# Largest group's experts token-stationary, gate and up in one 512-column product, the token's gate applied at the product

## The chip, the cores and the metric

The kernel runs on one core of a Trainium2 chip. The metric is the device time of one execution in microseconds (us). TensorE (PE) multiplies, ScalarE (ACT) and VectorE (DVE) work elementwise, GpSimd (POOL) does a few side jobs, and SyncE (SP) issues the loads. PE results land in PSUM (`PB`, four banks of 512 columns, and `Y`, four more), everything else is in SBUF.

## What is computed

Two blocks of two layers each over 256 tokens of width 1024. Each layer of the first block ends in a mixture of experts, which is where the change is:

```python
probs_g = softmax(xf @ w_group + b_group)             # 4 groups, top-1 group per token
in_group = logits of the 4 experts of that group      # top-2 experts inside it
gates = p_top * w_top, scattered to (T, 16)
h = silu(einsum('td,edf->tef', xf, w_gate)) * einsum('td,edf->tef', xf, w_up)   # D 1024, f 256
y = einsum('tef,efd->td', h * gates[:, :, None], w_down)
```

The second block has four dense gated networks (SwiGLU, width 2816) with the same inner shape, `(silu(h @ w_gate) * (h @ w_up)) @ w_down`, and attention, gating and convolution layers between them.

## The kernel before

All matrices are fp32. A product is made of three: each operand is split into a high part (`HI`, `XTH`, `HH`, an fp32r copy made by ACT) and a rest (`LO`, `XTL`, `HL`, a subtraction made by DVE), and `split_product` (L389 to L391) issues high*high, high*low and low*high. Weights come in **units** of 128x2048 values (1 MB): the gate matrix of one expert or 256-column chunk is one unit, up is one, down is one. SP loads a unit into a raw buffer (six of them during the experts), ACT writes its high part in two halves of 1024 columns, DVE its low part in two halves, and `w_split` counts the units that are split. The split parts have a ring of only three slots (`RING`), so a unit can be split only when PE has finished (`w_used`) the unit three before it.

Every engine has its own hand-written program, in `moe(layer)`. The four groups are sorted by size. The experts c = 0 to 3 of the largest group are run over all 256 tokens (**dense** experts below, "layer" is 0 or 1); the groups 1 to 3 are run on gathered tokens (c = 4 to 15, 12 experts), at most 128, 85 and 64 of them. What each step is:

- Router: `L719` makes the logits, DVE chooses and builds the one-hot selection `SEL` (`sel_ready`) and the gates in `SM` (`gt_ready`).
- Gather: PE multiplies the tokens by `SEL` for the eight 128-row pieces k (`L748`), ACT scales each out of PSUM (`gather_scaled`, L1383, three banks in turn), and between pieces 3 and 4 ACT splits unit gate0. Behind piece 7 it splits up0 and gate1. DVE splits gate0, then waits for `gw_full` (the slot gates, `L762`), copies these (`slot_gates`, L2183), then splits up0 and gate1.
- Gates of the dense experts: PE turns them (`L755`, two transposes), DVE copies them (`L2178`), POOL writes them to DRAM and reads them back broadcast over the 128 partitions into `GB` (`gates`, L2694 and L2697).
- Dense expert c: `cols_T(0)` and `cols_T(1)` hold 128 columns of the gate (then up) matrix in PE and stream the 256 tokens, 48 matmuls of 256 columns each, result with the hidden feature on the partitions. ACT makes silu (L1396), DVE the product (L2148, 128x512) and the multiplication by `GB` (`weigh`, L2159), ACT and DVE split the result into `HH` and `HL` (L1405, L1824), and PE runs the down product of c-1 behind the columns of c: `rows`, 24 matmuls of 512 columns.
- Gathered expert c: `gathered_cols` (L649 to L651), 24 matmuls of 256 columns for gate and as many for up, with the gathered tokens stationary. DVE applies the slot's gate as a scalar (L2152), PE turns the result in the middle of the next gate product (L672; for c = 5 to 7 also `SEL`, L678), ACT and DVE split it. `gather_high(p)` and `gather_low(p)` split the gathered tokens of group p; p = 1, 2 after c = 1, 2, and p = 3 after c = 5.
- POOL's `norm` (L2685, L2686) starts when `w_used` shows that the columns of c = 1 are done.

The networks of the second block run a different form (`ffn`): `pair` holds 128 tokens in PE and streams gate and up side by side, 512 columns, 48 matmuls in all. Four transposes of 128x128 (`turned`, L586) bring the result to the layout that `rows` wants; in the steady state they sit in the middle of `rows`.

Of the kernel before, what the change touches and what calls it, by code (L numbers as in the profile page):

```python
# [55 lines left out]
def build_kernel(nc, a, out):  # L56

    with ExitStack() as ctx:
# [55 lines left out]
        gate_dram = nc.dram_tensor("gate_scratch", (2, 4, S), F32, kind="Internal").ap()  # L114
# [209 lines left out]
        GB = ar(0, 4, S)  # L324
# [38 lines left out]
        def _(pe):  # L363
# [188 lines left out]

            def ffn(chunks):
                adjacent = n.v % RING != 0

                def pair(banks, spread, i=0, first=False, mid=None):

                    if first:
                        pe.wait_ge(s["w_split"], n.v + 2)
                    else:  # L560
                        pe.wait_ge(s["w_first"], n.next("wf") + i)
                        if mid is not None:
                            pe.wait_ge(s["w_split"], n.v + 1)
                    slots = slice(0, RING, 2) if spread else slice(n.v % RING, n.v % RING + 2)
                    n.v += 2
                    for k in range(KC):
                        if first:
                            fresh(k)
                        if k == KC // 2 and not first:
                            pe.wait_ge(s["w_split"], n.v + i * RING)  # L570
                            if mid is not None:
                                mid()
                        w = slice(k * UC, (k + 1) * UC)
                        for t in range(NT):
                            x = slice(t * P, (t + 1) * P)
                            mm = split_product(banks[t], XTH[:, k, x], XTL[:, k, x], HI[:, slots, w], LO[:, slots, w],
                                               k == 0, k == KC - 1)
                        if k == KC // 2 - 1:
                            mm.then_inc(s["w_half"], 1)
                    mm.then_inc(s["w_used"], 2)  # L580
# [124 lines left out]
            def moe(layer):  # L705
# [46 lines left out]
                gather(range(5))  # L752
                pe.wait_ge(s["gt_ready"], layer + 1)
                for t in range(NT):
# [1993 lines left out]
```

## Time and profile before

| | us |
|---|---|
| median of 3 runs | 1722.77 |
| lowest and highest | 1722.10, 1723.63 |
| the profiled execution | 1723.93 |
| its span, first to last instruction | 1722.2 |
| PE busy in it | 1670.1 (97%) |
| DVE busy | 1069.7 (62%) |
| ACT busy | 896.4 (52%) |
| mean granted TensorE clock | 0.996 |

PE is busy nearly all the time, so the time is the length of PE's programme plus its waits. Times "at" a number are us from the span's start. A row of the timeline gives start, duration, engine, line and operation; the idle time before it and what released it stand in brackets. Since matmuls overlap in the pipeline, the pitch (start to start) counts, not the duration of one.

### The profile page before, as it was taken

How to read it: one execution, taken by the hardware profiler on the slowest of the kernel's cores; microseconds unless marked ns; L12 is line 12 of the kernel's file. 1: busy time of each engine (PE TensorE's matmuls, PEld its weight loads, DVE VectorE, ACT ScalarE, POOL GpSimd, SP SyncE). 2: the span in 40 equal slices, each digit the busy share in tenths (PEclk: the TensorE clock that was granted, in tenths of full speed). 3: DMA queues.
4: the chain of work that ended last, by engine and by line, in shares of the span. 5: the costliest groups of instructions: out<-in, count | busy, mean ns of one | idle time of the engine just before them, and what ended most of it. 6: DMA issues, size and time to landing. Idle time of an engine off the chain costs nothing.

```text
span 1722.2 us, 24981 instructions
## 1 busy us (share of the span) xinstructions
PE 1670.1 (97%) x9821; PEld 1451.5 (84%) x9821; DVE 1069.7 (62%) x1410; ACT 896.4 (52%) x1273; POOL 82.1 (5%) x127
## 2 busy tenths in 40 slices
PE   8999999999989999999999999999999999999998
PEld 8998899878968998878887987888888888988886
DVE  7766577878556768875555466555555556665554
ACT  6555446765554457754445566444544445354443
POOL 8000020003000200000000000000000000000000
PEclk9999899999999999999999999999999999999999
DMA  8540767974304879755655334565555655545652
GB/s 265 158 147 25 237 217 251 339 265 156 115 1 152 273 234 334 269 174 171 196 188 169 114 111 163 177 197 186 179 174 192 190 175 171 191 161 176 205 180 89
DMA packets 236919, 317.13 MB, mean 184 GB/s; under 512 B 5609, under 2 KB 210752, under 8 KB 236832
## 3 DMA queue, kind: packets, MB, share of 16 engines
q1 hardware_dynamic: 234256, 309.09, 54.7%
q0 software_dynamic: 2576, 6.83, 1.5%
q8 instruction: 61, 1.00, 0.2%
q14 instruction: 26, 0.21, 0.0%
HBM read 314.84 MB, written 1.06 MB: 183 GB/s over the span
## 4 chain that ended last, share of the span: by engine, by line
PE 86%; DVE 7%; ACT 4%; issue 2%; DMA 1%; DVEq 0%; SPq 0%; ACTq 0%
PE PB L389 16%; PE PB L391 16%; PE PB L390 16%; PE Y L389 7%; PE Y L391 7%; PE Y L390 7%; PE PB L649 2%; DVE LO L1804 2%; PE PB L651 2%; PE PB L650 2%; ACT HI L1189 1%; PE Y L862 1%; PE PB L586 1%; PE PB L748 1%; DVE ST L1883 1%
## 5 line engine op out<-in xcount | busy, mean ns | idle before, releaser
L1804 DVE TENSOR_TENSOR LO<-RAW,HI 128x1024 fp32r<-128x1024 f32 (+3 forms) x322 | 375.4, 1211 | 135.4 <-ACT HI L1189 134.8
L1189 ACT ACTIVATE HI<-RAW 128x1024 fp32r<-128x1024 f32 (+3 forms) x322 | 313.3, 1024 | 78.0 <-PE Y L391 33.3
L389 PE MATMUL PB<-HI,XTH 128*128 128x512 f32 (+2 forms) x848 | 309.1, 365 | 2.2 <-DVE XTL L1853 1.5
L391 PE MATMUL PB<-HI,XTL 128*128 128x512 f32 (+2 forms) x848 | 307.8, 363 | 0.0
L390 PE MATMUL PB<-LO,XTH 128*128 128x512 f32 (+2 forms) x848 | 307.7, 363 | 0.0
L1989 DVE TENSOR_TENSOR LO<-RAW,HI 128x1024 fp32r<-128x1024 f32 x166 | 196.8, 1222 | 117.0 <-ACT HI L1321 97.9
L389 PE MATMUL PB<-XTH,HI 128*128 128x256 f32 x720 | 205.9, 286 | 5.2 <-DVE XTL L1824 2.2
L390 PE MATMUL PB<-XTL,HI 128*128 128x256 f32 x720 | 203.7, 283 | 0.0
L391 PE MATMUL PB<-XTH,LO 128*128 128x256 f32 x720 | 203.6, 283 | 0.0
L389 PEld LDWEIGHTS PB<-HI,XTH 128*128 128x128 f32 x848 | 160.0, 189 | 28.2 <-DVE XTL L1853 1.7
L391 PEld LDWEIGHTS PB<-HI,XTL 128*128 128x128 f32 x848 | 160.0, 189 | 25.0
L390 PEld LDWEIGHTS PB<-LO,XTH 128*128 128x128 f32 x848 | 160.0, 189 | 24.8
L389 PE MATMUL Y<-HI,HH 128*128 128x512 f32 x384 | 153.6, 400 | 1.1 <-DVE HL L1824 1.1
L391 PE MATMUL Y<-HI,HL 128*128 128x512 f32 x384 | 150.1, 391 | 0.0
L390 PE MATMUL Y<-LO,HH 128*128 128x512 f32 x384 | 149.8, 390 | 0.0
L389 PEld LDWEIGHTS PB<-XTH,HI 128*128 128x128 f32 x720 | 138.0, 192 | 7.7 <-DVE XTL L1824 2.6
L1321 ACT ACTIVATE HI<-RAW 128x1024 fp32r<-128x1024 f32 x83 | 84.0, 1051 | 110.2 <-PE PB L391 106.1
L390 PEld LDWEIGHTS PB<-XTL,HI 128*128 128x128 f32 x720 | 138.1, 192 | 0.4 <-issue 0.2
L391 PEld LDWEIGHTS PB<-XTH,LO 128*128 128x128 f32 x720 | 138.0, 192 | 0.0
L1804 DVE TENSOR_TENSOR LO<-AR,HI 128x1024 fp32r<-128x1024 f32 x96 | 121.0, 1310 | 1.6 <-ACT HI L1189 1.6
L1824 DVE TENSOR_TENSOR HL<-PB,HH 128x512 fp32r<-128x512 f32 (+3 forms) x64 | 36.1, 564 | 133.2 <-ACT HH L1341 93.8
L1189 ACT ACTIVATE HI<-AR 128x1024 fp32r<-128x1024 f32 x96 | 96.2, 1053 | 33.3 <-PE PB L391 23.0
(454 smaller groups left out, 2812.3 us busy)
## 6 DMA issues: line engine op xcount, KB each, us to landing
RAW<-in_ffn_pre_w_gate SPq DMA_DIRECT2D x22, 1024.0 KB, 5.4
RAW<-in_ffn_pre_w_up SPq DMA_DIRECT2D x22, 1024.0 KB, 7.3
RAW<-in_ffn_pre_w_down SPq DMA_DIRECT2D x22, 1024.0 KB, 4.9
RAW<-in_ffn_post_w_gate SPq DMA_DIRECT2D x22, 1024.0 KB, 5.4
RAW<-in_ffn_post_w_up SPq DMA_DIRECT2D x22, 1024.0 KB, 7.3
RAW<-in_ffn_post_w_down SPq DMA_DIRECT2D x22, 1024.0 KB, 4.9
AR<-in_w_gate SPq DMA_DIRECT2D x18, 1024.0 KB, 6.6
RAW<-in_w_down SPq DMA_DIRECT2D x18, 1024.0 KB, 5.5
```

What stands on the lines that cost most here:

```text
L389: pe.matmul(out_ap, ah, bh, start=start, stop=False)
L390: pe.matmul(out_ap, ah, bl, start=False, stop=False)
L391: return pe.matmul(out_ap, al, bh, start=False, stop=stop)
L586: mm = pe.transpose(PB[:, 2, j * S + t * P:j * S + (t + 1) * P], HT[:, t * UC + j * P:t * UC + (j + 1) * P], IDENT[:, :])
L649: pe.matmul(o, xh[:, k, :], HI[:, slot, w], start=k == 0, stop=False)
L650: pe.matmul(o, xh[:, k, :], LO[:, slot, w], start=False, stop=False)
L651: mm = pe.matmul(o, xl[:, k, :], HI[:, slot, w], start=False, stop=k == KC - 1)
L1189: act.activation(HI[:, slot, half], raw[:, half], ACT.Copy).then_inc(s["w_hi"], 1)
L1321: act.activation(HI[:, u % RING, 0:UNIT // 2], raw[:, 0:UNIT // 2], ACT.Copy).then_inc(s["w_hi"], 1)
L1804: ins = dve.tensor_tensor(LO[:, slot, c], raw_of(n.u)[0][:, c], HI[:, slot, c].bitcast(F32), ALU.subtract)
L1824: return dve.tensor_tensor(lo, src, hi.bitcast(F32), ALU.subtract)
L1989: ins = dve.tensor_tensor(LO[:, u % RING, c], raw_of(u)[0][:, c], HI[:, u % RING, c].bitcast(F32), ALU.subtract)
```

## The change

For the dense experts `cols_T` is replaced by the form of `ffn`: `pair` (moved out of `ffn` unchanged, as `first_halves`, `second_halves` and `low` are), one chain of 48 matmuls of 512 columns with the tokens stationary, the four transposes, and the down product. The token is then on the partitions, so that its gate is a scalar that DVE applies in the product itself. The two gate transposes on PE, the copy on DVE, POOL's three DMAs and the four `weigh` per layer go. The slot gates go to `Y` instead of `PB` bank 3. `gather_high(3)` and `gather_low(3)` move from behind c = 5 to behind c = 3. The diff, without the moved functions:

```diff
-                gather(range(5))
+                gather(range(KC))
                 pe.wait_ge(s["gt_ready"], layer + 1)
-                for t in range(NT):
-                    mm = pe.transpose(Y[0:4, 1, t * P:(t + 1) * P], SM[:, 64 + t * 16:68 + t * 16], IDENT[:, :])
-                mm.then_inc(s["rt_full"], 1)
-                gather(range(5, KC))
                 pe.wait_ge(s["xg_f"], x0 + KC - 1)
                 for p in range(1, 4):
                     for t in range(NT):
-                        mm = pe.matmul(PB[0:CAPS[p], 3, 4 * p:4 * p + 4], SEL[:, t, OFFS[p]:OFFS[p] + CAPS[p]],
+                        mm = pe.matmul(Y[0:CAPS[p], 1, 512 + 4 * p:516 + 4 * p], SEL[:, t, OFFS[p]:OFFS[p] + CAPS[p]],
                                        F1[:, t, :], start=t == 0, stop=t == 1)
                 mm.then_inc(s["gw_full"], 1)
-                for c in range(EXPERTS + 1):
-                    if 0 < c <= 4:
-                        pe.wait_ge(s["h_mul"], n.next("hm"))
-                    if c < 4:
-                        claim(0)
-                        cols_T(0, new=c == 0)
-                        if c == 0:
-                            read(1)
-                        cols_T(1)
-                    elif c < EXPERTS:
+                spread = n.v % RING != 0
+                def turned(c):
+                    for j in range(2):
+                        for t in range(NT):
+                            mm = pe.transpose(PB[:, 1, j * S + t * P:j * S + (t + 1) * P],
+                                              HT[:, t * UC + j * P:t * UC + (j + 1) * P], IDENT[:, :])
+                    mm.then_inc(s["ht_full"], 1)
+                def first_turned():
+                    pe.wait_ge(s["first_h"], n.next("fh", 2))
+                    turned(0)
+                def next_turned(c):
+                    def middle(q):
+                        if q == 2:
+                            read(0)
+                            read(2)
+                            turned(c)
+                    return middle
+                read(1)
+                read(3)
+                pair([PB[:, 1, :], PB[:, 3, :]], spread, first=True)
+                for c in range(1, 4):
+                    claim(0)
+                    claim(2)
+                    pair([PB[:, 0, :], PB[:, 2, :]], not spread, mid=first_turned if c == 1 else None)
+                    if c == 1:
+                        yclaim(0)
+                        yclaim(1)
+                        if layer == 0:
+                            pe.wait_ge(s["mk_done"], 1)
+                        pe.wait_ge(s["gw_sb"], layer + 1)
+                    pe.wait_ge(s["h_lo"], n.next("h"))
+                    rows(HH, HL, 0, c == 1, False, quarter=next_turned(c))
+                n.next("wf")
+                for c in range(4, EXPERTS + 1):
+                    if c < EXPERTS:
...
                         gathered_cols(0, c // 4, mid if c > 4 else None)
+                        pe.wait_ge(s["h_lo"], n.next("h"))
                         if c > 4:
-                            pe.wait_ge(s["h_lo"], n.next("h"))
                             if c < 8:
                                 pe.wait_ge(s["st_ready"], n.at("st") + c - 4)
                         gathered_cols(1, c // 4)
...
-                        pe.wait_ge(s["gt_sb"], layer + 1)
-                    if 0 < c <= 4:
-                        pe.wait_ge(s["h_lo"], n.next("h"))
-                        rows(HH, HL, 0, c == 1, False)
-                    elif c > 4:
-                        if c == 5:
-                            pe.wait_ge(s["gw_sb"], layer + 1)
+                    if c == 4:
+                        rows(HH, HL, 0, False, False)
+                    else:
                         gathered_rows(c - 1)
...
+                def dense(c):
+                    first_halves(1 if c == 0 else 2)
+                    n.v += 2
+                    act.wait_ge(s["w_used"], n.v)
+                    swapped = spread if c == 0 else not spread
+                    g = slice(UC, 2 * UC) if swapped else slice(0, UC)
+                    for t in range(NT):
+                        act.activation(SG[:, t * UC:(t + 1) * UC], PB[:, ((1, 3) if c == 0 else (0, 2))[t], g], ACT.Silu)\
+                            .then_inc(s["sg_done"], 1)
+                    second_halves(1 if c == 0 else 2)
                     if c:
-                        act.wait_ge(s["h_mul"], n.at("hm") + c)
-                    if c < 4:
-                        act.activation(SG[:, :], PB[:, 0, :], ACT.Silu).then_inc(p_free[0], 1)
-                    else:
-                        act.activation(SG[0:cap, 0:UC], PB[0:cap, 0, 0:UC], ACT.Silu).then_inc(p_free[0], 1)
+                        used()
+                        hidden(c)
                     split()
+                    if c == 0:
+                        hidden(0)
                 def hidden(c):
                     cap = CAPS[c // 4]
+                    act.wait_ge(s["ht_full"], n.next("htf"))
                     if c < 4:
-                        act.wait_ge(s["h_gb"], n.next("hg"))
-                        act.activation(HH[:, :, :], HT[:, :], ACT.Copy).then_inc(s["h_hi"], 1)
...
+                spread = n.v % RING != 0
+                for c in range(4):
+                    dense(c)
+                    if c:
+                        gather_high(c)
...
-                    if c in (1, 2):
-                        gather_high(c)
-                    if c == 5:
-                        gather_high(3)
...
-                def weigh(c):
-                    dve.wait_ge(s["gb_first" if c < 2 else "gb_in"], 16 * (layer + 1))
-                    ht = HT[:, :].rearrange("p (j t) -> p j t", j=2)
-                    dve.tensor_tensor(ht, ht, bc(GB[:, c, :].unsqueeze(1), 2, S), ALU.mult).then_inc(s["h_gb"], 1)
+                    dve.scalar_tensor_tensor(out=HT[0:cap, 0:UC], in0=SG[0:cap, 0:UC],
+                                             scalar=GW[0:cap, c // 4 - 1, c % 4:c % 4 + 1], in1=PB[0:cap, 1, 0:UC],
+                                             op0=ALU.mult, op1=ALU.mult).then_inc(s["h_mul"], 1)
+                def dense(c):
+                    low(0, 1 if c == 0 else 2)
+                    n.v += 2
+                    swapped = spread if c == 0 else not spread
+                    up = slice(0, UC) if swapped else slice(UC, 2 * UC)
+                    if c == 0:
+                        dve.wait_ge(s["gt_ready"], layer + 1)
+                    for t in range(NT):
+                        dve.wait_ge(s["sg_done"], n.next("sg"))
+                        b, h = ((1, 3) if c == 0 else (0, 2))[t], slice(t * UC, (t + 1) * UC)
+                        dve.scalar_tensor_tensor(out=HT[:, h], in0=PB[:, b, up], scalar=SM[:, 64 + 16 * t + c:65 + 16 * t + c],
+                                                 in1=SG[:, h], op0=ALU.mult, op1=ALU.mult)\
+                            .then_inc(s["first_h"] if c == 0 else p_free[b], 1)
+                    low(1, 1 if c == 0 else 2)
+                    if c:
+                        used()
+                        hidden(c)
+                    split()
+                    if c == 0:
+                        hidden(0)
...
-                        rest(HL[:, :, :], HT[:, :], HH[:, :, :]).then_inc(s["h_lo"], 1)
+                        rest(HL[:, :, :], PB[:, 1, :], HH[:, :, :]).then_inc(s["h_lo"], 1)
...
-                dve.wait_ge(s["rt_full"], 3 * layer + 3)
-                dve.tensor_copy(SM[0:4, 384:640], Y[0:4, 1, 0:S]).then_inc(s["gt_sb"], 1)
...
-                        ins = dve.tensor_copy(GW[0:CAPS[p], p - 1, :], PB[0:CAPS[p], 3, 4 * p:4 * p + 4])
+                        ins = dve.tensor_copy(GW[0:CAPS[p], p - 1, :], Y[0:CAPS[p], 1, 512 + 4 * p:516 + 4 * p])
...
+                spread = n.v % RING != 0
+                for c in range(4):
+                    dense(c)
+                    if c:
+                        gather_low(c)
...
-            def gates(layer):
-                pool.wait_ge(s["gt_sb"], layer + 1)
-                pool.dma_start(gate_dram[layer], SM[0:4, 384:640]).then_inc(s["gt_out"], 16)
-                pool.wait_ge(s["gt_out"], 16 * (layer + 1))
-                for lo, hi, name in ((0, 2, "gb_first"), (2, 4, "gb_in")):
-                    pool.dma_start(GB[:, lo:hi, :].rearrange("p e t -> p (e t)"),
-                                   gate_dram[layer, lo:hi].rearrange("e t -> (e t)").partition_broadcast(P))\
-                        .then_inc(s[name], 16)
```

PE at the start of the dense experts of layer 0, before: the last gather pieces, the slot gates, and the first unit. `w_split` here asks for gate0 alone.

```order
L755 MATMUL Y<-IDENT,SM 4x128 [waits gt_ready]
L755 MATMUL Y<-IDENT,SM 4x128
L748 MATMUL PB<-AR,XN 128x277 [waits xg_f]
...
L762 MATMUL PB<-SM,AR 128x4 [waits xg_f]
L762 MATMUL PB<-SM,AR 128x4
L762 MATMUL PB<-SM,AR 85x4 x2
L762 MATMUL PB<-SM,AR 64x4 x2
L389 MATMUL PB<-XTH,HI 128x256 [waits p_free0,w_split]
L390 MATMUL PB<-XTL,HI 128x256
L391 MATMUL PB<-XTH,LO 128x256
```

The same place now (`w_split` asks for two units, gate0 and up0):

```order
L746 MATMUL PB<-AR,XN 128x277 [waits xg_f]
L746 MATMUL PB<-AR,XN 128x277
L756 MATMUL Y<-SM,AR 128x4 [waits xg_f,gt_ready]
L756 MATMUL Y<-SM,AR 128x4
L756 MATMUL Y<-SM,AR 85x4 x2
L756 MATMUL Y<-SM,AR 64x4 x2
L387 MATMUL PB<-HI,XTH 128x512 [waits w_split,p_free0,p_free3,p_free1]
L388 MATMUL PB<-LO,XTH 128x512
L389 MATMUL PB<-HI,XTL 128x512
```

The transposes are gone, and the first matmul has moved behind the split of a second unit, while what stands ahead of it is otherwise the same.

DVE at the same place, before:

```order
L2178 COPY SM<-Y 4x256 [waits rt_full]
L1804 TENSOR_TENSOR LO<-AR,HI 128x1024 [waits w_hi] x2
L2183 COPY SM<-PB 128x4 [waits gw_full]
L2183 COPY SM<-PB 85x4
L2183 COPY SM<-PB 64x4
L1804 TENSOR_TENSOR LO<-AR,HI 128x1024 [waits w_hi] x4
```

and now:

```order
L1829 TENSOR_TENSOR LO<-AR,HI 128x1024 [waits w_hi] x2
L2216 COPY SM<-Y 128x4 [waits gw_full]
L2216 COPY SM<-Y 85x4
L2216 COPY SM<-Y 64x4
L1829 TENSOR_TENSOR LO<-AR,HI 128x1024 [waits w_hi] x4
```

Only the copy of the turned gates has gone; up0 (the first two of the four subtractions) still stands behind the slot gates.

ACT in the columns of c = 6, before (`L1388` is `gather_high(3)`, `L1435` the turned selection, `L1408` the high part of the hidden values of c = 5):

```order
L1189 ACTIVATE HI<-AR 128x1024 [waits w_used,raw_in4]
L1189 ACTIVATE HI<-AR 128x1024
L1388 ACTIVATE XTH<-AR 128x512 [waits xg_f]
L1435 ACTIVATE XTH<-PB 85x256 [waits ht_full]
L1408 ACTIVATE HH<-PB 128x2x128 [waits ht_full]
L1398 ACTIVATE HID<-PB 128x256 [waits h_mul,w_used]
```

and now:

```order
L1204 ACTIVATE HI<-AR 128x1024 [waits w_used,raw_in4]
L1204 ACTIVATE HI<-AR 128x1024
L1469 ACTIVATE XTH<-PB 85x256 [waits ht_full]
L1437 ACTIVATE HH<-PB 128x2x128 [waits ht_full]
L1410 ACTIVATE HID<-PB 128x256 [waits h_mul,w_used]
```

`gather_high(3)` no longer stands between the split of a unit and the two operations that PE waits for here.

## Rows read from the trace of the kernel before

**Rows 1.** The page: busy time, share and instructions of each engine.
```profile
PE 1670.1 (97%) x9821; PEld 1451.5 (84%) x9821; DVE 1069.7 (62%) x1410; ACT 896.4 (52%) x1273; POOL 82.1 (5%) x127
```
**Rows 2.** Busy time by stage: stretch, length, engines, then clock, DMA share, GB/s.
```profile
201.97:266.33 64.36, 63.05 (x458) 59.80 (x457) 45.32 (x40) 28.86 (x33) 14.01 (x8) 1.00 0.70 223
552.16:616.53 64.37, 63.05 (x458) 59.78 (x457) 45.21 (x40) 28.87 (x33) 13.99 (x8) 1.00 0.79 263
883.35:900.14 16.79, 16.79 (x77) 13.91 (x76) 8.65 (x9) 7.24 (x9) 0.00 (x0) 1.00 0.60 193
883.35:894.23 10.88, 10.88 (x49) 9.01 (x48) 5.42 (x5) 4.50 (x5) 0.00 (x0) 1.00 0.80 265
232.37:243.88 11.51, 11.51 (x97) 11.51 (x96) 11.51 (x8) 5.99 (x7) 7.06 (x4) 1.00 0.58 186
```
**Rows 3.** Timeline of PE, layer 0: the two waits inside the dense experts.
```profile
214.52 0.39 PE L389 MATMUL PB<-XTH,HI 128*128 128x256 f32 x1 [0.78 <-DVE HID L2148]
226.82 0.47 PE L389 MATMUL Y<-HI,HH 128*128 128x512 f32 x1 [0.53 <-DVE HL L1824]
```
**Rows 4.** Timeline of PE in a network of block two: four transposes inside `rows`.
```profile
896.95 0.60 PE L586 MATMUL PB<-IDENT,HID 128*128 128x128 f32 x4
897.31 0.48 PE L389 MATMUL Y<-HI,HH 128*128 128x512 f32 x1
```
**Rows 5.** Timeline of layer 0's start of the dense experts: PE, then ACT, then DVE.
```profile
201.97 0.39 PE L389 MATMUL PB<-XTH,HI 128*128 128x256 f32 x1
...
201.10 0.58 ACT L1383 ACTIVATE AR<-PB,PV 128x277 f32<-128x277 f32 x1 [0.35 <-PE PB L748]
201.58 3.90 ACT L1189 ACTIVATE HI<-AR 128x1024 fp32r<-128x1024 f32 x4
...
198.42 2.36 DVE L1804 TENSOR_TENSOR LO<-AR,HI 128x1024 fp32r<-128x1024 f32 x2
202.66 4.63 DVE L1804 TENSOR_TENSOR LO<-AR,HI 128x1024 fp32r<-128x1024 f32 x4 [0.29 <-ACT HI L1189]
```
**Rows 6.** Timeline of the same place in layer 1: PE's first column matmul, DVE's split of up0.
```profile
552.16 0.38 PE L389 MATMUL PB<-XTH,HI 128*128 128x256 f32 x1
552.86 4.64 DVE L1804 TENSOR_TENSOR LO<-AR,HI 128x1024 fp32r<-128x1024 f32 x4 [0.30 <-ACT HI L1189]
```
**Rows 7.** Timeline of a network's second `pair`: PE waits for a split by DVE.
```profile
763.64 1.22 DVE L1989 TENSOR_TENSOR LO<-RAW,HI 128x1024 fp32r<-128x1024 f32 x1
...
765.12 0.47 PE L389 MATMUL PB<-HI,XTH 128*128 128x512 f32 x1 [0.70 <-DVE LO L1989]
```
**Rows 8.** Timeline of expert c = 6, layer 0: ACT, DVE, PE.
```profile
288.89 0.62 ACT L1388 ACTIVATE XTH<-AR 128x512 fp32r<-128x512 f32 x1
...
290.15 0.42 DVE L1824 TENSOR_TENSOR HL<-PB,HH 128x256 fp32r<-128x256 f32 x1 [2.05 <-PE PB L651]
...
290.63 0.39 PE L649 MATMUL PB<-HI,CTH 128*128 128x256 f32 x1 [0.49 <-DVE HL L1824]
```
**Rows 9.** Timeline of DVE beside POOL's `norm`, layer 0; POOL's first row last.
```profile
226.68 0.69 DVE L2148 TENSOR_TENSOR HID<-HID,PB 128x512 f32<-128x512 f32 x1
229.33 6.80 DVE L1804 TENSOR_TENSOR LO<-AR,HI 128x1024 fp32r<-128x1024 f32 x2
...
226.44 2.42 POOL L2685 TENSOR_TENSOR X<-XN,LNGB 128x1024 f32<-128x1024 f32 x1 [20.75 <-issue]
```
**Rows 10.** Stages, as in Rows 2: where the clock fell, and a thin stretch without a fall.
```profile
175.00:180.00 5.00, 5.00 (x20) 4.43 (x21) 2.70 (x14) 0.21 (x1) 0.00 (x0) 0.52 0.01 2
180.00:185.00 5.00, 5.00 (x24) 5.00 (x25) 3.92 (x25) 1.49 (x2) 0.00 (x0) 0.50 0.17 34
185.00:190.00 5.00, 5.00 (x42) 5.00 (x41) 2.59 (x17) 0.60 (x1) 0.00 (x0) 0.95 1.07 352
392.00:395.00 3.00, 1.21 (x7) 0.74 (x7) 2.86 (x8) 1.30 (x2) 0.00 (x0) 1.00 0.00 0
395.00:398.00 3.00, 1.60 (x15) 1.36 (x13) 2.45 (x6) 2.07 (x5) 0.00 (x0) 1.00 0.00 0
```

More of the change, by code:

```diff
@@ L551, in mem_outputs, with pair @@
                 mm.then_inc(s["ao_full"], 1)
+            def pair(banks, spread, i=0, first=False, mid=None):
+                if first:
+                    pe.wait_ge(s["w_split"], n.v + 2)
+                else:
+                    pe.wait_ge(s["w_first"], n.next("wf") + i)
+                    if mid is not None:
+                        pe.wait_ge(s["w_split"], n.v + 1)
+                slots = slice(0, RING, 2) if spread else slice(n.v % RING, n.v % RING + 2)
+                n.v += 2
+                for k in range(KC):
+                    if first:
+                        fresh(k)
+                    if k == KC // 2 and not first:
+                        pe.wait_ge(s["w_split"], n.v + i * RING)
+                        if mid is not None:
+                            mid()
+                    w = slice(k * UC, (k + 1) * UC)
+                    for t in range(NT):
+                        x = slice(t * P, (t + 1) * P)
+                        mm = split_product(banks[t], XTH[:, k, x], XTL[:, k, x], HI[:, slots, w], LO[:, slots, w],
+                                           k == 0, k == KC - 1)
+                    if k == KC // 2 - 1:
+                        mm.then_inc(s["w_half"], 1)
+                mm.then_inc(s["w_used"], 2)
@@ L2054, in router @@
             def router(layer):
[L2056 removed]
+                dve.wait_ge(s["rt_full"], 2 * layer + 1)
                 dve.wait_ge(s["rb_in"], 16 * 4)
@@ L2144, in product @@
                     used()
-                    if n.at("hh") and c <= 4:
-                        dve.wait_ge(s["h_lo"], n.at("hh"))
-                    if c < 4:
-                        dve.tensor_tensor(HT[:, :], SG[:, :], PB[:, 1, :], ALU.mult).then_inc(s["h_mul"], 1)
-                        dve.wait_ge(s["h_mul"], n.next("hm"))
-                    else:
-                        n.next("hm")
-                        dve.scalar_tensor_tensor(out=HT[0:cap, 0:UC], in0=SG[0:cap, 0:UC],
-                                                 scalar=GW[0:cap, c // 4 - 1, c % 4:c % 4 + 1], in1=PB[0:cap, 1, 0:UC],
-                                                 op0=ALU.mult, op1=ALU.mult).then_inc(s["h_mul"], 1)
@@ L2191, in moe @@
                 split(2)
-                for c in range(EXPERTS):
+                spread = n.v % RING != 0
[3 more added lines that the diff above has]
+                        gather_low(c)
+                for c in range(4, EXPERTS):
                     used()
                     split()
-                    if c == 1:
-                        weigh(0)
-                        hidden(0)
                     product(c)
-                    if 0 < c < 4:
-                        weigh(c)
                     split()
-                    if c:
-                        used()
-                        if c < 4:
-                            hidden(c)
-                        if c % 4 == 0 and c > 4:
-                            group_low(c // 4 - 1)
-                        if 4 <= c < EXPERTS - 1:
-                            hidden(c)
-                        if c < EXPERTS - 1:
-                            split()
-                    if c in (1, 2):
-                        gather_low(c)
-                    if c == 5:
-                        gather_low(3)
+                    used()
+                    if c % 4 == 0 and c > 4:
+                        group_low(c // 4 - 1)
+                    if c < EXPERTS - 1:
+                        hidden(c)
+                        split()
                 hidden(EXPERTS - 1)
```

110 lines of the change are left out of this document (39 added, 71 removed).

## The prediction

> **What bounds the kernel now.** I read the page first: PE is busy 97% of the span [rows 1], so an edit counts if it shortens PE's own stream or one of its waits; DVE (62%) and ACT (52%) matter only where PE waits for them. Then the stages: the dense experts take 64.36 us in layer 0 and 64.37 us in layer 1, PE busy 63.05 us of each at full clock [rows 2]. That stretch runs from the first column matmul to the first matmul of c = 4. Its waits are two: 0.78 us for the product of c = 0, which opens the columns of c = 1, and 0.53 us for the low part of its hidden values [rows 3]. In the steady state PE does not wait, and `weigh`, the DRAM round trip and POOL's DMAs end no wait of PE's at all. So taking the broadcast away is worth nothing by itself; what is left is the shape of PE's stream and its start.
>
> **The dense stretch, new form.** The new form already runs in the same trace, in the networks of block two: one period (48 column matmuls, 24 down matmuls, four transposes) is 16.79 us, the 48 matmuls of 512 columns in it 10.88 us [rows 2]. Before, an expert's 96 matmuls of 256 columns take 11.51 us [rows 2], so the wide form saves 0.63 us per expert. The four transposes give most of it back: they hold PE for 0.36 us [rows 4], and the period less its 72 matmuls at 10.88/48 = 0.2267 us leaves 16.79 - 16.32 = 0.47 us for them with the slower matmuls behind. Per layer the new stretch has four column products, three down products (c = 3's stands behind c = 4's columns, before and after) and four transpositions: three periods and one more column product with transposes, 3 x 16.79 + 10.88 + 0.47 = 61.72 us. Before: 64.36 and 64.37. That is -2.64 and -2.65 us, with the two waits of [rows 3] in it: the first column product writes banks 1 and 3 and the next 0 and 2, so c = 1 need not wait for c = 0's product, and the hidden values of c = 0 are due only at the end of c = 1's columns.
>
> The Trainium skill's page "TensorE: Matmul & The Clock Gate", section "Back-to-back issue gap", gives N/2.4 + 2.5 ns at full clock; an estimate from it is 10.48 us for 96 matmuls of 256 columns and 10.36 us for 48 of 512, a gain of 0.12 us instead of 0.63. By that the transposes would cost more than the form saves and the eight experts would come out 4 us worse than my sum; both of this trace's fp32r pitches lie above the page's, the narrow one by more, and the rows decide.
>
> **The start of the stretch.** The old first product needs gate0 only and starts at 201.97 [rows 5]. The new one streams gate and up together and waits for both units. Where is up0 then? ACT scales gather piece 7 at 201.10, and only behind it, at 201.58, begins the high part of up0; DVE's low part is the first two of four subtractions from 202.66 [rows 5]. Two take 2.36 us (the row at 198.42), so up0 is ready at 205.02. PE follows a subtraction by DVE after 0.26 us (763.64 + 1.22 = 764.86 to 765.12 [rows 7]): start at 205.28 instead of 201.97, **+3.31 us**. In layer 1 the same: 552.86 + 2.36 + 0.26 = 555.48 against 552.16 [rows 6], +3.32 us. Nothing covers it: PE has no other work there. Does the change move the chain ahead? The removed copy stood on DVE ahead of gate0, which waits for ACT anyway; up0 waits for ACT, whose piece 7 waits for PE, whose piece 7 waits for a bank that ACT frees only behind the split of gate0. The two gate transposes (bounded by 0.36 us, the four of [rows 4]) fell into that slack. So 0 to 0.4 us per layer may come off; I take 0.
>
> **The other edits.** Moving `gather_high(3)` (0.62 us of ACT at 288.89) out of the columns of c = 6 lets the turned selection and the hidden values go earlier, and the 0.49 us that PE waits for them [rows 8] goes almost entirely; layer 1 has the same. I take -0.5 us per layer; bounds 0 and -0.6. In its new place it stands on ACT between the split of down3 and the silu of c = 4, which needs 24 column matmuls first (about 2.9 us), while the split and it take about 3.3 us from the same start: cost 0, at most 0.4 us. The product with the gate as a scalar is two DVE operations reading PSUM instead of one and a `weigh`; DVE gets less to do. The high parts of the next units are now made in halves, the second ones behind the silu. The transposes in the middle of a down product need the products 2.7 us after the columns end; in block two the same order keeps up without a wait [rows 2]. What differs here is POOL's `norm`: beside it a subtraction with both inputs in SBUF takes 3.4 us instead of 1.18 [rows 9, 5], a product reading PSUM 0.69 us as ever [rows 9]. In the new order the two second halves of gate2 and up2 fall there: about 4 us after the columns of c = 1 plus 4.4 us more, against 11.3 us until the second half of c = 2's columns asks for them (5.9 of down product, 5.4 of columns). Covered; if the products were slowed too (0.9 to about 2.6 us), the transposes would wait some 0.5 us per layer. Loads: SP's issues follow the splits, at most a few us later, with six buffers; ACT's waits in this part of the trace are for PE, none for a load.
>
> **The sum.** Per layer -2.64 + 3.31 - 0.5 = +0.17 us, both layers +0.3 us. The profiled execution is 1723.93 us, 1.16 us above the median, so it would be 1724.2, and against the median of 1722.77 I forecast **1723.1 us**. Bounds per layer: start +2.9 to +3.6, PE's slack at c = 6 0 to -0.6, POOL 0 to +0.5, silu of c = 4 0 to +0.4. That makes -0.3 to +1.9 us per layer, 1722 to 1726.5 in all, nearer the low end since the late items have cover.
>
> **Rivals.** (a) *The clock falls in the hole* (slower). PE would do nothing for 3.3 us behind matmuls of 4 columns. The trace has a fall: the clock is at 0.52 and 0.50 of full (1.2 GHz) from 175 to 185, in the thin router stretch of layer 0 [rows 10]; at half clock PE issued 24 matmuls in 5 us, 42 at nearly full [rows 10]. Some 10 us at half thus cost 10 x (42 - 24)/42 = 4.3 us if they fall on the first column product. Once: 1723.1 + 4.3 = 1727.4; in both layers 1731.7. Against it: from 392 to 398 PE was busy 2.81 of 6 us, on transposes mostly, and the clock stayed at 1.00 [rows 10], as it did in layer 1's router. It decides as soon as one fall lasts over some 7 us. The skill's page on TensorE, section "HAM oscillation", speaks against the change here: idle gaps in PE bring the clock down and should be closed. By that rule rival (a) is the outcome; the rows are divided. I give it 0.16.
> (b) *The hole is not there, or small* (faster). Should up0 be ready sooner than I read, say 1 us after the old start, the layers give -2.64 + 1.0 - 0.5 each: -4.3 us, 1718.5. The order of ACT and DVE is unchanged there, so only an error in my chain allows it: 0.07.
> (c) *POOL or ACT is late* at the bounds above: +1 to +3 us, 1725. 0.12.
> The forecast itself, the gain eaten by the start: 0.65.
>
> **Range and chances.** 0.65 + 0.12 reach to 1726.5 and one fall of the clock to 1727.4; the rest of (a) and most of (b) stay out. Range 1721.4 to 1727.5. A measurement tells 0.2%, 3.4 us: faster (below 1719.3) 0.07; slower (above 1726.2) 0.16, nearly all of it (a); same 0.77.
>
> **What would show it.** In the trace after: column products at a pitch of 0.227 us; the dense stretch from first column matmul to c = 4 at 61.7 us; an idle time of about 3 us ahead of the first, released by DVE's subtraction, in both layers; no wait at c = 1; the wait at c = 6 gone; transposes in `rows` without idle time. Granted clock 1.00 around 205 and 555, or (a) is right. The prediction is wrong if the idle time is under 2 us, if the stretch is over 63 us, or if the gathered experts (c = 4 to 15) get longer.

## The result, and the profile of the changed kernel

The changed kernel takes **1728.52 us** (median of 15 runs, 1725.33 to 1730.82), the kernel before 1723.63 us beside it (1719.20 to 1725.67): the ratio is **1.0028, 95% interval 1.0019 to 1.0037**. It is slower by some 5 us, where 1723.1 us was forecast, with 1727.5 as the upper end. The profiled execution took 1728.86 us.

The page's row of PE, then the dense stretch of each layer (stretch, length, engines, then granted clock, DMA share, GB/s), which answers to the first two rows of [rows 2]:
```profile
PE 1671.9 (97%) x9465; PEld 1438.1 (83%) x9465; DVE 1062.8 (62%) x1408; ACT 896.1 (52%) x1281; POOL 80.1 (5%) x121
```
```profile
203.92:267.39 63.47, 63.47 (x280) 52.35 (x281) 39.63 (x35) 25.55 (x34) 13.43 (x6) 0.97 0.57 189
557.26:621.77 64.51, 64.51 (x281) 53.17 (x282) 39.63 (x35) 25.56 (x34) 13.44 (x6) 0.96 0.67 222
```
PE is now busy in all of either stretch: the two waits of [rows 3] are gone. But the stretches run at a mean clock of 0.97 and 0.96, where before it was 1.00. The timeline of PE at the start, layer 0, shows why (start, us, engine, line, operation, tile, shape, count, idle time before and what ended it):
```profile
199.54 1.20 PE L756 MATMUL Y<-SM,AR 128*128 128x4 f32 x12
203.92 0.47 PE L387 MATMUL PB<-HI,XTH 128*128 128x512 f32 x1 [3.17 <-DVE LO L1829]
...
204.92 0.63 PE L387 MATMUL PB<-HI,XTH 128*128 128x512 f32 x1
205.34 0.63 PE L388 MATMUL PB<-LO,XTH 128*128 128x512 f32 x1
...
208.34 0.40 PE L387 MATMUL PB<-HI,XTH 128*128 128x512 f32 x1
208.58 0.39 PE L388 MATMUL PB<-LO,XTH 128*128 128x512 f32 x1
```
The last slot gates begin at 199.54 and the first pair at 203.92, after 3.17 us of nothing, released by DVE's low part as forecast. From the third on the matmuls come every 0.43 us instead of every 0.23 us, until 207.9 (in layer 1 from the first, 557.26, until 562.9). The windows of the same places, of the router, of the second layer's attention, and of a place in the second block:
```profile
175.00:180.00 5.00, 5.00 (x29) 4.54 (x28) 3.59 (x18) 0.41 (x2) 0.00 (x0) 0.71 0.00 2
180.00:185.00 5.00, 5.00 (x29) 5.00 (x29) 4.34 (x28) 1.49 (x2) 0.00 (x0) 0.61 0.41 102
200.00:205.00 5.00, 1.83 (x14) 1.54 (x14) 3.99 (x7) 4.11 (x5) 0.00 (x0) 0.94 0.98 293
205.00:210.00 5.00, 5.00 (x18) 3.96 (x17) 0.93 (x1) 0.00 (x0) 0.00 (x0) 0.72 0.92 333
480.00:485.00 5.00, 4.11 (x16) 3.34 (x16) 3.06 (x8) 2.13 (x6) 0.00 (x0) 0.66 0.00 0
555.00:560.00 5.00, 2.74 (x7) 2.22 (x8) 4.27 (x4) 2.45 (x3) 0.00 (x0) 0.60 1.06 380
560.00:565.00 5.00, 5.00 (x18) 4.01 (x17) 0.00 (x0) 0.00 (x0) 0.00 (x0) 0.72 1.10 358
565.00:570.00 5.00, 5.00 (x24) 4.14 (x23) 1.23 (x1) 1.06 (x1) 0.00 (x0) 1.00 0.98 347
1440.00:1445.00 5.00, 5.00 (x31) 5.00 (x31) 4.52 (x9) 3.18 (x5) 0.00 (x0) 0.66 0.01 3
```
Behind the idle time of either layer the clock falls from its upper level (2.4 GHz) to the lower (1.2 GHz; 0.60 and 0.72 are means over windows that hold both). It fell in the attention of layer 1 and near 1440 us too, where it stayed at 1.00 in the kernel before, and less than before in the router [rows 10]. The places where PE waits, for the whole program (engine, tile, line, releaser: us in all, times, longest):
```profile
PE PB L387 <- DVE LO L1829: 6.3, 2, 3.2
...
PE PB L647 <- DVE HL L1849: 2.0, 4, 0.6
```
The first is the new hole, once per layer. The second is the gathered experts' wait for hidden values; in the kernel before the same view has six of them:
```profile
PE PB L649 <- DVE HL L1824: 3.0, 6, 0.6
```
The two of c = 6 [rows 8] are gone.

**Where the 4.9 us of span went** (1722.2 to 1727.1), between the two profiled executions. In the old kernel the first column matmul comes 1.07 us behind the start of the slot gates, in either layer:
```profile
200.90 1.14 PE L762 MATMUL PB<-SM,AR 128*128 128x4 f32 x12
201.97 0.39 PE L389 MATMUL PB<-XTH,HI 128*128 128x256 f32 x1
```
Now it comes 4.38 us behind it. Layer 0: the start +3.31, the stretch 63.47 - 64.36 = -0.89, c = 6 -0.5. Layer 1: +3.31, 64.51 - 64.37 = +0.14, -0.5. The router's shorter fall -1.4, the fall in the attention +1.3, the one near 1440 us +1.0 (PE's wait at 1435.31 in the old kernel comes 4.31 us later now, the one at 1530.16 comes 5.29 us later). Sum +5.8; smaller shifts take 0.9 us of it back, 0.4 in the gathered experts of layer 1 and 0.4 behind 1535 us.

### The profile page after: what moved, and what is told of

Its sections match the earlier page's. It is cut to its first block, busy times and chain, and to the rows that moved or that the text cites. A ratio compares the mean times of both kernels' runs of the same rounds, so it can differ in the third digit from the quotient of the medians.

```text
span 1727.1 us, 24240 instructions
## 1 busy us (share of the span) xinstructions
PE 1671.9 (97%) x9465; PEld 1438.1 (83%) x9465; DVE 1062.8 (62%) x1408; ACT 896.1 (52%) x1281; POOL 80.1 (5%) x121
## 4 chain that ended last, share of the span: by engine, by line
PE 87%; DVE 7%; ACT 4%; issue 1%; DMA 1%; DVEq 0%; SPq 0%; ACTq 0%
PE PB L387 17%; PE PB L389 16%; PE PB L388 16%; PE Y L387 7%; PE Y L389 7%; PE Y L388 7%; PE PB L647 2%; DVE LO L1829 2%; PE PB L648 2%; PE PB L649 2%; ACT HI L1204 1%; PE Y L877 1%; PE PB L584 1%; PE PB L746 1%; DVE ST L1908 1%
## 5 line engine op out<-in xcount | busy, mean ns | idle before, releaser
L1829 DVE TENSOR_TENSOR LO<-RAW,HI 128x1024 fp32r<-128x1024 f32 (+2 forms) x306 | 356.4, 1210 | 116.2 <-ACT HI L1204 115.2
L387 PE MATMUL PB<-HI,XTH 128*128 128x512 f32 (+2 forms) x976 | 361.2, 370 | 8.5 <-DVE LO L1829 6.3
L389 PE MATMUL PB<-HI,XTL 128*128 128x512 f32 (+2 forms) x976 | 359.3, 368 | 0.0
L388 PE MATMUL PB<-LO,XTH 128*128 128x512 f32 (+2 forms) x976 | 359.1, 368 | 0.0
L1204 ACT ACTIVATE HI<-RAW 128x1024 fp32r<-128x1024 f32 (+2 forms) x306 | 297.3, 1023 | 62.9 <-PE Y L389 33.3
L1333 ACT ACTIVATE HI<-RAW 128x1024 fp32r<-128x1024 f32 x91 | 92.5, 1052 | 132.1 <-PE PB L389 126.0
L387 PE MATMUL PB<-XTH,HI 128*128 128x256 f32 x464 | 133.4, 287 | 4.0 <-DVE XTL L1849 2.2
L389 PE MATMUL PB<-XTH,LO 128*128 128x256 f32 x464 | 132.0, 284 | 0.0
L388 PE MATMUL PB<-XTL,HI 128*128 128x256 f32 x464 | 131.9, 284 | 0.0
L387 PEld LDWEIGHTS PB<-XTH,HI 128*128 128x128 f32 x464 | 89.7, 193 | 6.3 <-DVE XTL L1849 2.6
L1339 ACT ACTIVATE HI<-RAW 128x1024 fp32r<-128x1024 f32 x91 | 92.0, 1057 | 0.0
```

The costliest lines, as they stand in the source:

```text
L387: pe.matmul(out_ap, ah, bh, start=start, stop=False)
L388: pe.matmul(out_ap, ah, bl, start=False, stop=False)
L389: return pe.matmul(out_ap, al, bh, start=False, stop=stop)
L1204: act.activation(HI[:, slot, half], raw[:, half], ACT.Copy).then_inc(s["w_hi"], 1)
L1333: act.activation(HI[:, u % RING, 0:UNIT // 2], raw[:, 0:UNIT // 2], ACT.Copy).then_inc(s["w_hi"], 1)
L1339: act.activation(HI[:, u % RING, c], raw_of(u)[0][:, c], ACT.Copy).then_inc(s["w_hi"], 1)
```

## The experiments

The kernel before ran beside each batch; all its medians lie between 1722.95 and 1724.17 us. **Theory A**, the rival (a) of the prediction: hole, gain and moved gather are as forecast, and what was added is the clock's fall behind the hole. **Theory B**: the column products with the token's gate, or what follows them, cost more than the sum had it.

**1. The hole filled.** The changed kernel, with 13 products that nobody reads in the idle time:
```diff
+                stay_awake(13)
                 read(1)
                 read(3)
                 pair([PB[:, 1, :], PB[:, 3, :]], spread, first=True)
```


> The changed kernel with 13 idle-run matmuls of 512 columns on PE (results unused, bank 0) between the slot gates and the first column product, in both layers. Nothing else differs; the first product still waits for two units. Theory A (the clock falls because PE stands still for 3.2 us, and that is what makes the change slower): the fillers take 13 x 0.227 = 2.95 us of the 3.2 us, the first column matmul stays where it is (3.3 us late), but the clock stays at 1.00 behind it; the first 72 column matmuls run at a pitch of 0.227 to 0.230 us instead of 0.251 and 0.265. The time falls by 1.7 + 2.7 = 4.4 us against the changed kernel, to 1724 us, level with before (within 1 us). Rival B (the clock falls for the thin work ahead of the hole, gather and slot gates, or the wide products are what is slower): the clock falls all the same and the time stays at 1728 us. Rival C (fillers delay the start): the first column matmul comes later than 3.5 us after the last slot gate, 1725 to 1726 us.

Measured: 1723.03 us, ratio 0.9998 (0.9988 to 1.0009). PE's timeline in layer 0:
```profile
200.54 3.24 PE L635 MATMUL PB<-CTH 128*128 128x512 f32 x13
203.79 0.47 PE L387 MATMUL PB<-HI,XTH 128*128 128x512 f32 x1
```
The pair starts as late as before (0.13 us earlier), but the matmuls come at 0.23 us at once, and the clock is 1.00 from 200 to 215 and from 555 to 570. Nothing but dead work was added, and the 5 us are gone, as theory A has it. The dense stretch of layer 0, 203.79 to 265.65, now takes 61.86 us. It also gives the time of the change without falls in the hole, which is that of the kernel before.

**2. Half the hole filled.** Six products instead of 13.
```diff
-                stay_awake(13)
+                stay_awake(6)
```

> The changed kernel with six instead of thirteen products of 512 columns between the last slot gates and the first pair, so that some 1.9 us of the 3.2 us of idle time are left. If the clock falls only with the whole hole, it is as with thirteen: pitch 0.227 us in the first column products, 1722 to 1724 us. If 1.9 us of idle time behind the slot gates bring it down too, the pitch is again above 0.25 and the time 1726 to 1729.

Measured: 1721.99 us, 0.9995 (0.9986 to 1.0005).
```profile
202.19 1.66 PE L635 MATMUL PB<-CTH 128*128 128x512 f32 x6
205.43 0.47 PE L387 MATMUL PB<-HI,XTH 128*128 128x512 f32 x1 [1.58 <-DVE LO L1830]
205.73 0.39 PE L388 MATMUL PB<-LO,XTH 128*128 128x512 f32 x1
```
1.58 us of idle time remain (1.9 were expected), and the clock stays at 1.00 behind it in both layers; none of the ten runs has a mean clock below 0.996, and none of the changed kernel's is above 0.994. So this hole need not be closed, only shortened.

**3. The hole in the kernel before**, without the new form:
```diff
                         claim(0)
+                        if c == 0:
+                            pe.wait_ge(s["w_split"], n.v + 2)
                         cols_T(0, new=c == 0)
```


> The kernel before, with one wait more: the first column product of each layer waits until the second unit is split too, as the changed kernel's does. Form of the products unchanged. Theory A: idle time of 3.2 us ahead of the first product in both layers, the clock falls there as in the changed kernel; 2 x 3.3 + 2 to 5 us for the clock: 1732 to 1735 us. Rival B (only the wide form loses the clock): the clock stays, 1723.6 + 6.6 = 1730.2 us.

Measured: 1734.25 us, 1.0075 (1.0061 to 1.0088), as theory A has it.
```profile
202.29 0.55 PE L389 MATMUL PB<-XTH,HI 128*128 128x256 f32 x1 [3.08 <-issue]
```
```profile
200.00:205.00 5.00, 2.71 (x13) 2.74 (x14) 4.46 (x4) 2.64 (x3) 1.10 (x2) 0.52 1.11 356
205.00:210.00 5.00, 5.00 (x36) 5.00 (x36) 0.00 (x0) 0.00 (x0) 0.00 (x0) 0.80 1.02 382
...
560.00:565.00 5.00, 5.00 (x24) 5.00 (x25) 2.10 (x2) 0.28 (x1) 0.65 (x2) 0.50 1.08 368
```
The profile names no releaser for the 3.08 us ("issue"), but they end as the added wait should: DVE's two subtractions of up0 run from 199.83 to about 202.2. The same fall in both layers, in the old instruction stream. The hole is enough to bring it; neither the wide product nor the token's gate has a part in it. Between the medians lie 11.3 us (12.9 by the ratio); 2 x 3.1 are the waits, and the rest was not taken apart into falls.

**4. The move of `gather_high(3)` and `gather_low(3)` undone** in the changed kernel, to see whether it was what removed the waits at c = 6.
```diff
-                    if c:
+                    if 0 < c < 3:
                         gather_high(c)
...
+                    if c == 5:
+                        gather_high(3)
```


> The changed kernel with the split of group 3's gathered tokens moved back behind c = 5, where it stood before. Read from the trace, since 1 us is less than a time can tell: if its move is what took the wait at c = 6 away, an idle time of 0.4 to 0.5 us, released by the low part of the hidden values, is back at c = 6 in both layers; if the new form of the dense experts did that, the wait stays away. Span within the changed kernel's scatter, 1724 to 1730 us.

Measured, one run: 1734.63 us (span 1732.8, outside the expected 1724 to 1730), at a mean clock of 0.988, with falls in five stretches, so that the time itself says nothing of the move. The waits do, in the sum and in the row of c = 6, layer 0:
```profile
PE PB L647 <- DVE HL L1851: 3.3, 7, 0.6
293.64 0.39 PE L647 MATMUL PB<-HI,CTH 128*128 128x256 f32 x1 [0.49 <-DVE HL L1851]
```
Against 2.0 us in four (above), the two waits of 0.49 us are back, the second at 652.09 in layer 1, and with them one of 0.30 us at 642.42 that neither kernel had. The move gave what it was said to give.

**5. No hole by other means.** The first expert's gate product alone first, as matmuls of 256 columns, then its up product; `up0` is then split while the gate's matmuls run. All other experts keep the 512-column form.
```diff
-                pair([PB[:, 1, :], PB[:, 3, :]], spread, first=True)
+                for q in range(2):
+                    slot = unit()
+                    c0 = (1 - q if spread else q) * UC
+                    for k in range(KC):
...
+                            mm = split_product(PB[:, 2 * t + 1, c0:c0 + UC], XTH[:, k, x], XTL[:, k, x],
+                                               HI[:, slot, w], LO[:, slot, w], k == 0, k == KC - 1)
```


> The changed kernel, but the first expert's columns are made as two chains of 48 matmuls of 256 columns, gate first, then up, tokens stationary, same banks. The first chain waits for gate0 only. Theory A (the start is the whole loss): PE starts 3.3 us earlier in each layer, the idle time is gone and with it the fall of the clock; the first product takes 11.51 instead of 10.88 us. Per layer -3.3 + 0.63 and -1.7 or -2.7 for the clock: 1728.5 - 5.4 - 4.4 = 1718.8 us, about 5 us under before. Rival B (clock falls for another reason): 1723. Rival C (up0 is late for the second chain, or a later wait appears at the second expert since its first half is split later): a new idle time of 1 to 2 us at c = 0 or c = 1, 1720 to 1722 us.

Measured: 1722.42 us, 0.9996 (0.9987 to 1.0006). Theory A's 1718.8 is missed by 3.6 us, and the time is near those of the rivals B and C, although the stretch did what theory A says: the clock stays at 1.00, against B, and there is no new wait, against C.
```profile
199.51 1.20 PE L756 MATMUL Y<-SM,AR 128*128 128x4 f32 x12
200.64 0.39 PE L387 MATMUL PB<-HI,XTH 128*128 128x256 f32 x1
```
```profile
200.64:263.18 62.54, 62.54 (x330) 53.72 (x329) 42.57 (x40) 28.82 (x37) 13.44 (x6) 1.00 0.65 210
554.33:616.86 62.53, 62.53 (x331) 53.72 (x329) 42.57 (x40) 28.80 (x37) 13.45 (x6) 1.00 0.75 249
480.00:485.00 5.00, 5.00 (x17) 3.86 (x17) 2.22 (x6) 2.24 (x5) 0.00 (x0) 0.50 0.00 0
485.00:490.00 5.00, 5.00 (x17) 3.86 (x17) 2.22 (x6) 2.24 (x5) 0.00 (x0) 0.50 0.00 0
```
```profile
477.74 1.19 PE L1001 MATMUL Y<-AR,NSUF 128*128 128x256 f32 x2 [2.48 <-DVE AR L2415]
...
498.40 0.43 PE L1012 MATMUL Y<-AR 128*64 128x128 f32 x2 [0.97 <-DVE AR L2428]
```
No idle time at the start, and 1.82 and 1.84 us less than before in the two stretches. In the profiled execution what was won there was lost later: 1.1 us at a fall near 396, and 4.8 us some 200 us behind the stretch, in the last heads of the second layer's attention, at half clock (20.66 us between the two rows above, 15.87 between the same two in the kernel before).

A second measurement of the same kernel, on another chip:

> The gate-first kernel a second time, on another chip, for a narrower interval and another profiled execution. If its falls of the clock in the second layer's attention belong to it, they are there again and the time is 1721 to 1723.5; if they were chance, the time is 1718 to 1721.

Measured: 1719.62 us, 0.9981 (0.9970 to 0.9992), 0.8 us from the 1718.8 of the first expectation. The time is the one given for chance, yet the fall in the attention was there again in the profiled execution, shorter (0.89 from 475 to 480, 0.77 from 480 to 485): neither expectation holds as a whole.

**6. Does the attention's fall hang on its moment, or on its idle time?** First the gate-first kernel with layer 0's end later by 11 products:
```diff
-                stay_awake(10)
+                stay_awake(10 if layer else 21)
                 scatter(3)
```

> The kernel with the gate's product first, with 21 instead of 10 products of 512 columns ahead of the last scatter of layer 0, so that all that follows comes up to 2.5 us later. If the fall in the second layer's attention hangs on the moment at which its thin heads come, it goes or changes: 1719 to 1722 us. If it hangs on the work itself, the fall stays and the time is that of the gate-first kernel plus 2.5 us at most: 1722.5 to 1725.

Measured: 1722.42 us, 0.9990 (0.9980 to 1.0000), between the two expectations. In the profiled execution the attention's fall stayed (0.60, 0.50, 0.62 in the windows of 4 us from 476); the router's went, and one came at 64 us, where the code is the same in all of these kernels. In its ten runs the mean clock is 0.995 in the median, against 0.993 for gate first without the delay, and the one run at 0.999 took 1716.75 us. Then four products in each of the heads 7 to 11, in the gate-first kernel and in the kernel before:
```diff
+                if h >= 7:
+                    claim(0, counted=False)
+                    for _ in range(4):
+                        pe.matmul(PB[:, 0, :], XTH[:, 0, 0:P], XTH[:, 0:2, :], start=True, stop=True)
```


> The kernel with the gate's product first, with four products of 512 columns more for each of the heads 7 to 11 of the second layer's attention, on bank 0, behind the scores of the next head and ahead of the wait for that head's logarithm; their results are not read. Theory A (the gate-first form saves the hole of 3.3 us and keeps the 2.6 us of the dense stretch in each layer, and loses 4 to 5 us of it again because TensorE's granted clock falls in the thin heads of that attention): no stretch of that attention below 1.00, and 1717 to 1719.5 us, 0.997 to 0.998 of the time before. Theory B (the fall there is not what costs; the gain of the dense stretch is given back elsewhere): still 1722 to 1723.

> The kernel before with the same four products in the heads 7 to 11 of the second layer's attention. The control: if these products do no more than keep the clock where it now and then falls, the time before moves by less than 1 us (1721.5 to 1723.5; its own attention ran at 1.00 in the trace), and if they delay the heads, it comes out 1 to 3 us longer.

Measured: 1724.55 us, 1.0006 (0.9991 to 1.0020), and 1726.05 us, 1.0014 (1.0004 to 1.0023). Theory A's 1717 to 1719.5 us was missed, and the control is longer than expected: the first still has a fall at 475 (1.35 us of the head's wait were left), and both now have one at the router of layer 1, where the kernel before has none. At an equal mean clock the kernel before is 0 to 1 us slower with these products than without (1723.6 and 1723.6 at 0.996, one run with them; 1725.2 and 1724.8 at 0.995; 1726.2 and 1725.2 at 0.994), so the delay of the heads is the smaller part of its loss, and the rest goes with a lower mean clock. The last try fits the products to the waits (ten, then two each, then five):
```diff
-                    for _ in range(4):
+                    for _ in range({7: 10, 11: 5}.get(h, 2)):
```

> The kernel with the gate's product first, with ten products of 512 columns for head 7, two each for heads 8 to 10 and five for head 11 of the second layer's attention, on bank 0 and not read: as much as fits the waits of 2.48, 0.48 and 1.33 us of TensorE there. If idle time of more than 1 us in those heads is what brings the clock down in the gate-first kernel, it stays at 1.00 there, and since the heads come no later than before, the time is 1717 to 1720 us (ratio 0.996 to 0.998). If the falls only move to another thin stretch, as with four products for each head, the time is 1721 to 1725.

Measured: 1721.50 us, 0.9989 (0.9978 to 1.0001), in the range given for falls that move.
```profile
475.00:480.00 5.00, 5.00 (x26) 3.71 (x25) 3.72 (x9) 3.41 (x9) 0.00 (x0) 1.00 0.00 0
530.00:535.00 5.00, 5.00 (x24) 4.48 (x23) 2.80 (x13) 0.57 (x2) 0.00 (x0) 0.60 0.00 0
535.00:540.00 5.00, 5.00 (x16) 4.23 (x16) 4.28 (x27) 1.49 (x2) 0.00 (x0) 0.50 0.21 51
```
The attention keeps 1.00, as expected there, and there is a fall in the router, 55 us later. Filling one thin stretch does not buy a run without falls.

**The runs by their mean clock.** Median time in us (number of runs), by the mean granted clock of the run; "before" holds the 79 runs beside the experiments:

| mean clock | before | changed | holes filled (1, 2) | gate first (5) |
|---|---|---|---|---|
| 0.990 | | 1730.6 (3) | | 1724.6 (1) |
| 0.991 | | 1729.2 (3) | | 1723.8 (2) |
| 0.992 | 1728.5 (2) | 1728.5 (3) | | 1722.2 (2) |
| 0.993 | | 1726.5 (2) | | 1722.4 (8) |
| 0.994 | 1725.2 (2) | 1725.5 (4) | 1726.1 (2) | 1720.6 (3) |
| 0.995 | 1724.8 (22) | | | 1719.0 (1) |
| 0.996 | 1723.6 (21) | | 1724.0 (8) | 1718.1 (6) |
| 0.997 | 1722.3 (17) | | 1722.0 (4) | 1717.0 (1) |
| 0.998 | 1721.2 (3) | | 1721.0 (2) | |
| 0.999 | 1719.7 (12) | | 1719.6 (5) | |

Down a column is what falls cost; along a row is what the code costs. The changed kernel stands in a row with the kernel before: its code costs nothing and gains nothing. It is only never above 0.994. (The comparison takes a fall to cost about the same wherever it comes. The columns agree with that: from 0.994 to 0.997 the kernel before gains 2.9 us and gate first 3.5.) The gate-first kernel is 4 to 6 us below its neighbours at the same clock, and over both measurements (24 runs) its median is 1721.9 us against 1723.4 us for the 79 runs of the kernel before beside the experiments: its clock is 0.993 in the median, theirs 0.996.

## Why the prediction was wrong

- **Start of the stretch**, +3.31 us per layer: right. From the start of the slot gates to the first column matmul it is 4.38 us in both layers instead of 1.07, and the idle time of 3.17 us ends with DVE's subtraction.
- **Dense stretch in the new form**, 61.72 us: right, once the clock is set aside. The column matmuls behind the slow stretch come every 0.2266 us as in [rows 2], c = 1 does not wait, and the four transposes hold PE for 0.35 us, as in [rows 4]:
```profile
221.98 0.60 PE L766 MATMUL PB<-IDENT,HID 128*128 128x128 f32 x4
222.33 0.47 PE L387 MATMUL PB<-HI,XTH 128*128 128x512 f32 x1
```
  With the hole filled the stretch takes 61.86 us (experiment 1). In the changed kernel the two are 1.75 and 2.79 us above 61.72, and the clock's loss lies in their first matmuls. At 63.47 and 64.51 us they are past the 63 us that the prediction named as a sign that it is wrong.
- **c = 6**, -0.5 us: right, and the move is its cause (experiment 4).
- **POOL and ACT late**, rival (c): nothing of it. The stretches hold no wait of PE.
- **The sum**, +0.3 us: right for the code alone. Experiments 1 and 2 gave ratios of 0.9998 and 0.9995, and the table's rows show the changed kernel level with the kernel before.
- **The step that failed** is the clock's term. The sum has none: full clock behind the hole was the forecast, and a fall there was left to rival (a), at a chance of 0.16. It measured 1.75 and 2.79 us, 4.5 us in both layers. The ground given, "Against it: from 392 to 398 PE was busy 2.81 of 6 us, on transposes mostly, and the clock stayed at 1.00" is a true reading and was poor evidence: there the idle time came in two pieces, of 1.79 and 2.03 us, while the hole is one piece of 3.2 us. One stretch in one execution that did not fall was taken for a rule; in other executions that very stretch fell (0.66 from 396 to 400 in experiment 5). The clock fell in the hole in each of the profiled executions that had it (changed, 3, 4), both layers each time, and in none where it was filled whole or by half. The Trainium skill's page "TensorE: Matmul & The Clock Gate", section "HAM oscillation — how this bites in real kernels", says that long idle gaps of PE bring its clock down and that a kernel should have none. In the hole this case's traces agree, at 1.75 and 2.79 us a fall.
- **The size of a fall**, 4.3 us: about twice too high. The fall was taken as 10 us long, from the router; behind the hole the busy part at the lower clock lasted 3.4 us in layer 0 and 5.6 us in layer 1. In layer 1 the clock was down before the first matmul, so part of that fall lies in the idle time and costs nothing. Two falls at the prediction's price would be 8.6 us; the two measured are 4.5, and with the 0.3 us of the sum that is the 4.9 us between the medians. The other falls of this pair of executions, +1.3, +1.0 and -1.4 us, nearly cancel.
- **What was missed altogether**: a fall is not tied to its place. The changed kernel, the kernel with the hole filled and the kernel before all have this wait in the attention, the same 2.48 us long; the changed kernel first:
```profile
480.89 1.19 PE L988 MATMUL Y<-AR,NSUF 128*128 128x256 f32 x2 [2.48 <-DVE AR L2402]
...
498.09 0.43 PE L999 MATMUL Y<-AR 128*64 128x128 f32 x2 [0.97 <-DVE AR L2415]
```
```profile
480.41 0.67 PE L973 MATMUL Y<-AR,NSUF 128*128 128x256 f32 x2 [2.48 <-DVE AR L2377]
...
496.28 0.43 PE L984 MATMUL Y<-AR 128*64 128x128 f32 x2 [0.98 <-DVE AR L2390]
```
  Above it was followed by half clock (1.19 us for a pair that takes 0.67 below), and the stretch to the last head took 17.20 us instead of 15.87; below by none. Nine executions were profiled with this wait unfilled; seven have a fall behind it, those of the kernel before and of experiment 2 kept 1.00. Why one falls and the next does not stays open, and with it why the gate-first kernel runs at a lower mean clock: a longer end of layer 0 (experiment 6) did not take the fall away, filling the wait did, and then another place fell. What the new form of the dense experts does to the clock 200 us later is thus not shown. One execution each can't tell chance from cause there.

## What to carry to other kernels

A form that needs two operands split before its first product starts later than one that needs one; if the saving is small, make the first product in the old shape and keep the new one for the rest. Price a new idle stretch of PE behind small matmuls at its length and at a fall of the clock behind it, and try to shorten it with work that nobody reads: here six products of 512 columns took the ratio from 1.0028 to 0.9995, 5 us. Look for falls elsewhere before doing more of it: dead work in another stretch made the kernel before slower. And compare kernels by time and mean clock together: gate first is 4 to 6 us faster at the same clock, and since it ran at a lower clock, its median shows 1.5 us of that.

## What the runs showed of the hardware that was not expected

- An idle time of 3.1 to 3.2 us behind small matmuls brought the clock to its lower level in every profiled case (six of six, two in each of three kernels); 1.58 us at the same place never did (two); 2.48 us in the attention did in seven executions of nine. No run has an idle time of 3 us behind full-sized matmuls, so how much the small ones ahead of it matter is not shown.
- Kernels whose code is alike there had falls in different thin stretches: near 64, 175, 396, 480, 750, 944, 1436 us. The three executions with one near 64 us (experiments 3, 6's first and last) have none in the router of layer 0; of the nine others, eight have. What came earlier in the run may bear on a later fall, then; twelve executions are few for it, and how is open. A mean clock of 0.999 instead of 0.996 is worth 3.9 us to the kernel before, nearly as much as the edit under study costs.
- With the attention filled by dead work (experiment 6), all three kernels had a fall in the router of layer 1, where none of the other nine had one (1.00 from 528 to 544), and the kernel before became slower by these products (1.0014).
